# Two transfers in flight instead of three: a landing wait ahead of each weight transfer in an eight-core decoder block

## The chip, the cores and the metric

The kernel runs on the 8 cores of one Trainium2 chip. Each core computes 64 of the 512 tokens and reads all weights itself; no data passes between cores. The metric is the device time of the slowest core, in microseconds (us), median of several runs.

## What is computed

One layer of a decoder block on x of 512 tokens by 2048 channels, in float32. Cut to the products that read weights:

```python
h = rmsnorm(x, mix_pre_g)
proj = h @ w_in                                   # 2048 x 7168
a = a_val * sigmoid(a_gate); a = depthwise_conv(a, 31 taps); a = silu(layernorm(a))
y_a = a @ w_a_out                                 # 1024 x 2048
mixed = einsum(pooled, pool_w)                    # 4 groups of 256 x 256
y_b = (mixed * pool_scale) @ w_b_out              # 1024 x 2048
x = x + rmsnorm((g_a * y_a + g_b * y_b) @ w_o, mix_post_g)
up = depthwise_conv(rmsnorm(x, ffn_pre_g) @ w_up, 3 taps)   # 2048 x 11264
x = x + rmsnorm((gelu(u_gate) * u_val) @ w_down, ffn_post_g)  # 5632 x 2048
e = (p @ w_ple) * sigmoid(x @ w_ple_gate)         # 2048 x 2048
x = x + rmsnorm(e, ple_post_g)
```

## The kernel before

**The weights are the stream.** Each core streams some 252 MB of weights once from memory through a ring of five slots, `raw` (`RAW_SLOTS`), of 2048 KB each. `UNITS` (the list in the head of the program) sets their order: twenty units of `w_in` (numbers 0 to 19), then one unit `pool_w` (1024 KB, number 20, called `U_POOL`), four of `w_b_out`, the other eight gate units of `w_in`, four of `w_a_out`, eight of `w_o`, 44 of `w_up` and 22 of `w_down` interleaved, `U_PLE` (1536 KB of `w_ple`), then the last stage, which the change calls the gate: `U_GATE`, one whole unit of `w_ple_gate`, seven more units of it (`U_GATE + 1` to `LAST`) in two pieces of 1024 KB each, and `U_PLE_END`, two pieces of 256 KB at the very end. `PIECES` lists which units go in pieces.

**Who issues.** SyncE's queue (SP) issues all weight transfers, in the order of `UNITS`, and does nothing else between the load of x and the store of the output. Each transfer covers 128 partitions and is spread over the core's 16 DMA engines; each engine works off its own share in the order of issue, and each adds 1 to the transfer's semaphore, so 16 means landed in full. Whole units count on `raw_in[s]`, one semaphore per slot `s`; each piece has a semaphore of its own, `piece_in[u][i]`.

**When it issues.** Before unit `u` SP waits for one thing: that TensorE has used both halves of unit `u - 5`, the last owner of the slot (`halves_used`, L393 to L403). The first five units wait for nothing.

**Who takes the data.** Each 2048-column half of a unit is rounded by ScalarE into `hi` (L808, group `hi<-raw`), then VectorE puts the rest into `low` in place (L1123, `low<-raw,hi`), and TensorE multiplies both (helper lines L477, L479, L647, L759). ScalarE waits for the landing, VectorE for ScalarE, TensorE for both; TensorE's last product of a half frees it. `pool_w`, `w_b_out` and `w_ple` are read by TensorE directly.

Of the kernel before, what the change touches and what calls it, by code (L numbers as in the profile page):

```python
# [60 lines left out]
RAW_SLOTS = 5  # L61
# [30 lines left out]
U_GATE = len(UNITS)  # L92
# [110 lines left out]
def build(nc, x_rows, columns, consts, p_t, w, gains, out):  # L203
    ctx = ExitStack()
    with ctx:  # L205
# [117 lines left out]
        def pe_out(i):  # L323

            rows, _, a, b = E_PARTS[i]
            return ps[rows, (5, 6, 7, 5)[i], 0:b - a]
# [11 lines left out]
        raw_in = [sem(f"raw_in{s}") for s in range(RAW_SLOTS)]  # L338
        x_in = [sem(f"x_in{i}") for i in range(2)]
        par_in, con_in, p_in, out_done = (sem(n) for n in ("par_in", "con_in", "p_in", "out_done"))  # L340
        piece_in = {u: [sem(f"piece_in{u}_{i}") for i in range(len(parts))] for u, parts in PIECES.items()}
# [28 lines left out]
        def used(u, h=1):  # L370

            return 2 * u + h + 1
# [9 lines left out]
        @body.sync  # L382
        def _(sp):
            for i in range(2):
                part = slice(i * D // 2, (i + 1) * D // 2)
                sp.dma_start(resid[0:ROWS, part], x_rows[:, part]).then_inc(x_in[i], 16)
            for u, (name, *at) in enumerate(UNITS):

                if u >= RAW_SLOTS:
                    sp.wait_ge(halves_used, used(u - RAW_SLOTS))  # L390
                s, src = u % RAW_SLOTS, w[name]
                if name == "pool_w":
                    sp.dma_start(raw[:, s, 0:HALF], src).then_inc(raw_in[s], 16)  # L393
                    continue
                for i in at:
                    src = src[i]
                if u in PIECES:
                    for i, part in enumerate(PIECES[u]):
                        part = slice(*part)
                        sp.dma_start(raw[:, s, part], src[:, part]).then_inc(piece_in[u][i], 16)  # L400
                    continue
                part = slice(0, PLE_LATE if u == U_PLE else UNIT)
                sp.dma_start(raw[:, s, part], src[:, part]).then_inc(raw_in[s], 16)  # L403
            for pair in range(PAIRS):
                sp.wait_ge(y_ready, pair + 1)
                sp.dma_start(block(out, 2 * pair), x_pair(pair)[LOWER]).then_inc(out_done, 16)
            sp.wait_ge(out_done, 16 * NG)
# [386 lines left out]
        def _(act):  # L794
# [234 lines left out]
            def f_high(j):  # L1029
# [4 lines left out]
                f(f_st[:, j % (LAG + 1), :, 0], ff[:], ACT.Copy).then_inc(f_hi_ready, 1)  # L1034

            gate_end = {g + 1: j for j, (g, _) in enumerate(U_UP)}
            val_end = {v + 1: j for j, (_, v) in enumerate(U_UP)}
            for u in range(U_UP[0][0] + 2, U_PLE):
                for h in range(2):
# [466 lines left out]
```

## Time and profile before

| what | us |
|---|---|
| median of 3 runs | 764.52 |
| lowest and highest of them | 764.18 and 764.97 |
| the profiled execution, its own time | 766.76 |
| its span (slowest core, core 3) | 764.9 |
| spans of the eight cores | 759.4 to 764.9 |
| TensorE, VectorE, ScalarE busy on core 3 | 689.4, 632.8, 566.7 |
| weights read | 251.67 MB on SP's queue |

The span runs from the first to the last instruction of a core; the profiled execution's own time is 1.9 us more. Times of each core are counted from its own first instruction. In a view of stretches, "DMA share" is the mean busy share of the core's 16 DMA engines, so one engine alone busy gives 0.06.

### The profile page before, as it was taken

The page shows a single profiled execution, that of the slowest core. Times are in us where ns is not written, and L with a number is a line of the kernel's source. Part 1 is how long each engine was busy: PE and PEld are TensorE (multiplying, and loading weights), DVE is VectorE, ACT ScalarE, POOL GpSimd, SP SyncE. Part 2 cuts the span into 40 slices and gives each one's busy share as a digit, 9 for nine tenths or more (in the row PEclk, how much of TensorE's full clock was granted, in tenths as well). Part 3 has the DMA queues.
Part 4 walks back from the last instruction along what each step waited for, and adds up shares of the span by engine and source line. Part 5 has one row for each costly group of instructions (what it writes and reads, how often), then busy time and mean ns, then how long its engine had stood idle before and what let it go on. Part 6 is the DMA issues. An engine that isn't in the chain of part 4 may idle for free. (4 is left out here: it accounts for less than half of the span.)

```text
span 764.9 us, 7574 instructions; the slowest of 8 cores (759.4 to 764.9 us)
## 1 busy us (share of the span) xinstructions
PE 689.4 (90%) x2826; PEld 418.9 (55%) x2826; DVE 632.8 (83%) x668; ACT 566.7 (74%) x651; POOL 18.8 (2%) x27
## 2 busy tenths in 40 slices
PE   1999999999999998999999999898889798978975
PEld 1666654534545554555656565555455455554655
DVE  2778889699879979978788888977787888887886
ACT  2867999765796868877767677866776776766884
POOL 0000000000000000500000000000000000000011
PEclk9999999999999999888888888999999999999986
DMA  9999999999999999999999999999999999999981
GB/s 285 335 344 347 338 344 338 342 344 343 338 342 348 345 344 339 341 344 337 340 342 344 342 333 349 337 332 348 338 341 335 344 344 345 342 341 341 337 291 31
DMA packets 19476, 253.13 MB, mean 331 GB/s; under 512 B 2248, under 2 KB 2248, under 8 KB 3184
## 3 DMA queue, kind: packets, MB, share of 16 engines
q1 hardware_dynamic: 18960, 251.67, 96.2%
q10 hardware_dynamic: 304, 0.60, 0.3%
q8 instruction: 22, 0.36, 0.2%
q0 software_dynamic: 176, 0.38, 0.2%
q14 instruction: 14, 0.11, 0.0%
HBM read 252.12 MB, written 0.52 MB: 330 GB/s over the span
## 5 line engine op out<-in xcount | busy, mean ns | idle before, releaser
L1123 DVE TENSOR_TENSOR low<-raw,hi 128x2048 fp32r<-128x2048 f32 (+1 forms) x230 | 514.5, 2264 | 98.5 <-ACT hi L808 96.9
L808 ACT ACTIVATE hi<-raw 128x2048 fp32r<-128x2048 f32 (+1 forms) x230 | 425.9, 1885 | 80.0 <-DMA raw<-w_up 30.1
L477 PE MATMUL ps<-hi,x_hi 128*66 128x512 f32 x348 | 144.9, 416 | 0.8 <-ACT hi L808 0.8
L479 PE MATMUL ps<-hi,x_lo 128*66 128x512 f32 x348 | 144.1, 414 | 0.0
L477 PE MATMUL ps<-low,x_hi 128*66 128x512 f32 x348 | 100.8, 414 | 3.8 <-DVE low L1123 3.7
L477 PE MATMUL ps<-hi,xg_hi 128*66 128x512 f32 (+1 forms) x224 | 90.2, 403 | 4.7 <-ACT hi L808 4.6
L479 PE MATMUL ps<-hi,xg_lo 128*66 128x512 f32 (+1 forms) x224 | 89.1, 398 | 0.0
L647 PE MATMUL ps<-low,f_st 128*128 128x512 f32 x176 | 54.2, 432 | 26.2 <-DVE low L1123 25.9
L477 PEld LDWEIGHTS ps<-low,x_hi 128*66 128x66 f32 x348 | 49.9, 146 | 42.1 <-DVE low L1123 8.8
L477 PEld LDWEIGHTS ps<-hi,x_hi 128*66 128x66 f32 x348 | 50.8, 146 | 36.2 <-ACT hi L808 2.8
L479 PEld LDWEIGHTS ps<-hi,x_lo 128*66 128x66 f32 x348 | 50.9, 146 | 33.6 <-issue 0.7
L477 PE MATMUL ps<-low,xg_hi 128*66 128x512 f32 (+1 forms) x224 | 62.5, 400 | 6.0 <-DVE low L1123 5.2
L647 PEld LDWEIGHTS ps<-low,f_st 128*128 128x128 f32 x176 | 33.1, 202 | 44.1 <-DVE low L1123 38.7
L647 PE MATMUL ps<-hi,f_st 128*128 128x512 f32 x176 | 52.4, 423 | 3.4 <-ACT hi L808 3.2
L477 PEld LDWEIGHTS ps<-low,xg_hi 128*66 128x66 f32 (+1 forms) x224 | 31.0, 148 | 32.2 <-DVE low L1123 17.8
L477 PEld LDWEIGHTS ps<-hi,xg_hi 128*66 128x66 f32 (+1 forms) x224 | 33.3, 149 | 26.1 <-ACT hi L808 8.1
L479 PEld LDWEIGHTS ps<-hi,xg_lo 128*66 128x66 f32 (+1 forms) x224 | 33.4, 149 | 17.8 <-issue 0.3
L896 ACT ACTIVATE product<-a_t,par 128x66 f32<-128x66 f32 x152 | 39.6, 341 | 4.2 <-DVE conv L1171 3.8
L647 PEld LDWEIGHTS ps<-hi,f_st 128*128 128x128 f32 x176 | 34.5, 203 | 13.3 <-ACT hi L808 4.5
L1006 ACT ACTIVATE stage<-ps,rstd 66x512 f32<-66x512 f32 x22 | 14.8, 675 | 30.3 <-PE ps L477 30.3
L495 PE MATMUL ps<-raw,mixed 128*66 128x512 f32 x64 | 27.7, 593 | 1.1 <-issue 1.1
L477 PE MATMUL ps<-hi,m_hi 128*66 128x512 f32 x64 | 25.4, 397 | 0.0
(167 smaller groups left out, 527.3 us busy)
## 6 DMA issues: line engine op xcount, KB each, us to landing
raw<-w_up SPq DMA_DIRECT2D x44, 2048.0 KB, 18.4
raw<-w_in SPq DMA_DIRECT2D x28, 2048.0 KB, 21.7
raw<-w_down SPq DMA_DIRECT2D x22, 2048.0 KB, 20.6
raw<-w_o SPq DMA_DIRECT2D x8, 2048.0 KB, 17.9
raw<-w_ple_gate SPq DMA_DIRECT2D x14, 1024.0 KB, 20.3
raw<-w_b_out SPq DMA_DIRECT2D x4, 2048.0 KB, 18.9
raw<-w_a_out SPq DMA_DIRECT2D x4, 2048.0 KB, 18.1
raw<-w_ple_gate SPq DMA_DIRECT2D x1, 2048.0 KB, 20.6
```

Of the source, the lines that this page charges most:

```text
L477: mm = pe.matmul(o, x_hi[:, first + k, 0:rows], cols, start=is_hi and first + k == 0, stop=not is_hi and first + k == chunks - 1)
L479: pe.matmul(o, x_lo[:, first + k, 0:rows], cols, start=False, stop=False)
L495: mm = pe.matmul(ps[0:NEAR, bank], x_st[:, k, EXT - NEAR:], raw[:, u % RAW_SLOTS, k * W:(k + 1) * W], start=k == 0, stop=k == HC - 1)
L647: mm = pe.matmul(ps[:, banks[b]], x_st(k), part[:, i * W:(i + 1) * W], start=is_hi and k == 0, stop=not is_hi and k == chunks - 1)
L808: f(hi[:, q % HI_SLOTS, a:b], raw[:, u % RAW_SLOTS, h * HALF + a:h * HALF + b], ACT.Copy).then_inc(hi_ready, 1)
L896: f(product[:, n % PRODUCTS, q], a_t[:, c, k:k + NEAR], ACT.Identity, scale=param(C_CAW + k * HC + c)).then_inc(product_ready, 1)
L1006: f(stage[0:NEAR, 2 * (j % 2) + side], ps[0:NEAR, up_bank(j, side)], ACT.Identity, scale=rstd[0:NEAR, R_X2:R_X2 + 1]).then_inc(up_ready, 1)
L1123: dve.tensor_tensor(low[:, u % RAW_SLOTS, part], raw[:, u % RAW_SLOTS, part], as_f32(hi[:, q % HI_SLOTS, a:b]), ALU.subtract).then_inc(lo_ ...
```

## The change

SP gets a second wait ahead of a transfer. In the list of units: unit `u` (from number 2 on) is issued only once unit `u - 2` has landed in full. `pool_w` itself gets no such wait, and neither does the first of the units in pieces, `U_GATE + 1`. From `U_GATE + 2` on, each piece waits until the piece three before it has landed; where that lies in `U_GATE`, which is whole, it waits for the whole unit. The wait for the slot stays and comes first. Nothing else changes: sizes, order, slots and all work of the other engines are the same.

```diff
                 if u in PIECES:
                     for i, part in enumerate(PIECES[u]):
                         part = slice(*part)
+                        if u > U_GATE + 1:
+                            n = 2 * (u - U_GATE) + i - 3
+                            sp.wait_ge(piece_in[U_GATE + n // 2][n % 2] if n > 1 else raw_in[U_GATE % RAW_SLOTS], 16 if n > 1 else 16 * (U_GATE // RAW_SLOTS + 1))
                         sp.dma_start(raw[:, s, part], src[:, part]).then_inc(piece_in[u][i], 16)
                     continue
+                if u >= 2:
+                    sp.wait_ge(raw_in[(u - 2) % RAW_SLOTS], 16 * ((u - 2) // RAW_SLOTS + 1))
                 part = slice(0, PLE_LATE if u == U_PLE else UNIT)
                 sp.dma_start(raw[:, s, part], src[:, part]).then_inc(raw_in[s], 16)
```

No instruction changes its place. On SP's queue, the last stage of the changed program reads so (each row a transfer, in brackets what it waits for; `piece_in113_1` is the second piece of unit 113, which is `U_GATE + 1`; `raw_in2` here is `U_GATE`'s landing):

```order
L408 DMA raw<-w_ple 128x3072 [waits raw_in4,halves_used]
L408 DMA raw<-w_ple_gate 128x4096 [waits raw_in0,halves_used]
L403 DMA raw<-w_ple_gate 128x2048 [waits halves_used]
L403 DMA raw<-w_ple_gate 128x2048
L403 DMA raw<-w_ple_gate 128x2048 [waits raw_in2,halves_used]
L403 DMA raw<-w_ple_gate 128x2048 [waits piece_in113_0]
L403 DMA raw<-w_ple_gate 128x2048 [waits piece_in113_1,halves_used]
L403 DMA raw<-w_ple_gate 128x2048 [waits piece_in114_0]
```

Before, the same rows carry only the waits for `halves_used`.

## Rows read from the trace of the kernel before

**Rows 1.** The page: the span in 40 slices, then the DMA queue
```profile
PE   1999999999999998999999999898889798978975
...
DMA  9999999999999999999999999999999999999981
GB/s 285 335 344 347 338 344 338 342 344 343 338 342 348 345 344 339 341 344 337 340 342 344 342 333 349 337 332 348 338 341 335 344 344 345 342 341 341 337 291 31
...
q1 hardware_dynamic: 18960, 251.67, 96.2%
```
**Rows 2.** Waits of SP's queue: who it waited for, us in total, times, longest
```profile
SPq L403 <- PE ps L477: 501.3, 83, 21.7
SPq L403 <- PE ps L647: 104.9, 19, 8.6
```
**Rows 3.** The page: DMA issues, xcount, KB each, median us from issue to landing
```profile
raw<-w_up SPq DMA_DIRECT2D x44, 2048.0 KB, 18.4
raw<-w_in SPq DMA_DIRECT2D x28, 2048.0 KB, 21.7
...
raw<-w_ple_gate SPq DMA_DIRECT2D x14, 1024.0 KB, 20.3
```
**Rows 4.** L403, issue to landing in us over its 112 transfers
```profile
DMA to landing us min/median/max: 12.0/19.3/37.0
```
**Rows 5.** The chain that ended last, in order of time: start us, us, what
```profile
634.85 22.41 DMA raw<-w_up
...
671.18 22.73 DMA raw<-w_down
...
720.32 19.50 DMA raw<-w_ple_gate
739.83 0.02 issue
```
**Rows 6.** Stretches of core 3: PE, PEld, DVE, ACT, POOL busy, PEclk, DMA share, GB/s
```profile
300.00:540.00 240.00, 229.46 (x926) 142.96 (x926) 205.11 (x217) 180.42 (x179) 9.63 (x12) 0.86 1.00 341
```
**Rows 7.** The same columns, end of the stream, core 3
```profile
740.00:742.00 2.00, 1.31 (x6) 0.76 (x5) 1.32 (x2) 1.82 (x1) 2.00 (x1) 0.81 0.89 315
742.00:744.00 2.00, 1.64 (x11) 1.33 (x9) 2.00 (x1) 1.59 (x2) 0.33 (x1) 0.81 0.39 157
744.00:746.00 2.00, 1.47 (x11) 1.47 (x12) 2.00 (x3) 1.93 (x3) 0.00 (x0) 0.81 0.13 54
746.00:748.00 2.00, 2.00 (x18) 2.00 (x17) 2.00 (x3) 1.71 (x3) 0.00 (x0) 0.81 0.06 24
```
**Rows 8.** The same columns, end of the stream, core 7
```profile
742.00:744.00 2.00, 1.98 (x13) 1.77 (x14) 1.44 (x2) 1.98 (x4) 0.00 (x0) 0.81 0.93 371
744.00:746.00 2.00, 2.00 (x15) 2.00 (x16) 2.00 (x3) 2.00 (x4) 0.00 (x0) 0.81 0.49 191
746.00:748.00 2.00, 1.64 (x12) 1.43 (x11) 2.00 (x3) 1.95 (x4) 0.00 (x0) 0.81 0.05 18
```
**Rows 9.** ScalarE in order of time, core 3: start us, us, what, idle before
```profile
721.31 1.92 ACT L808 ACTIVATE hi<-raw 128x2048 fp32r<-128x2048 f32 x1 [1.05 <-DMA raw<-w_ple_gate]
...
730.81 1.92 ACT L808 ACTIVATE hi<-raw 128x2048 fp32r<-128x2048 f32 x1 [1.26 <-DMA raw<-w_ple_gate]
```
**Rows 10.** The same of core 7, the same two pieces
```profile
719.61 1.92 ACT L808 ACTIVATE hi<-raw 128x2048 fp32r<-128x2048 f32 x1 [1.32 <-DMA raw<-w_ple_gate]
...
728.31 1.92 ACT L808 ACTIVATE hi<-raw 128x2048 fp32r<-128x2048 f32 x1 [0.99 <-DMA raw<-w_ple_gate]
```
**Rows 11.** Cores: us from the first to the last instruction, granted clock
```profile
core 1: 762.3 us, clock 0.931
...
core 3: 764.9 us, clock 0.937
...
core 7: 763.0 us, clock 0.935
```
**Rows 12.** SP in order of time: the store of the output
```profile
761.01 1.16 SPq L406 DMA_DIRECT2D out<-resid  x2
```
**Rows 13.** Stretches of core 3 around the store's first bytes, columns of group 6
```profile
761.50:762.00 0.50, 0.00 (x0) 0.00 (x0) 0.15 (x1) 0.00 (x0) 0.00 (x0) 0.50 0.00 0
762.00:762.20 0.20, 0.00 (x0) 0.00 (x0) 0.00 (x0) 0.00 (x0) 0.00 (x0) 0.50 0.06 20
```
**Rows 14.** The page, DMA issues: the store, us to landing
```profile
out<-resid SPq DMA_DIRECT2D x2, 128.0 KB, 2.5
```

## The prediction

> **What bounds the kernel now.** I read the page's slices first: the DMA line stands at 9 in the first 38 slices, and the GB/s line under it between 332 and 349 from the second slice to the 38th [rows 1]. In a long stretch of the middle the share is 1.00 at 341 GB/s [rows 6]. TensorE is as full in the slices, but its wait lies elsewhere: the chain that ended last goes through transfers of 19 to 23 us each, with 14 and 26 us of engine work between the three shown [rows 5]. So the stream of weights sets the pace, and the pace is one unit of 2048 KB (2.097 MB) in 2.097 / 0.341 = 6.15 us, one piece of 1024 KB in 3.07 us.
>
> Next the queue that issues. SP waits for TensorE almost all the time: 501.3 us and 104.9 us, over 100 waits [rows 2]. That looks like a stream held up by the engines, and it isn't: what SP waits to issue lies behind others. From issue to landing a unit takes 18.4 to 21.7 us [rows 3], that is 18.4 / 6.15 = 3.0 to 3.5 units in flight, and never less than 12.0 us or 2 units [rows 4]. A wait of SP costs nothing while the DMA engines have work in hand. Five slots turn in 5 x 6.15 = 30.8 us, so a slot is given back some 30.8 - 18.4 = 12.4 us after its landing.
>
> Last the end of the stream, where one sees how far the 16 DMA engines are apart. On core 3, the slowest, the share is already 0.89 from 740 to 742 us, 0.39 and 0.13 after that, and 0.06, one engine of 16, from 746 to 748 [rows 7]. On core 7 it holds 0.93 to 744 us and is down to 0.05 after 746 [rows 8]. Core 3 had moved most of its bytes first and yet takes its pieces last: ScalarE begins the same two pieces at 721.31 and 730.81 on core 3, at 719.61 and 728.31 on core 7, each time as the landing releases it [rows 9, 10]. A transfer counts as landed when the slowest engine has its share in, and on core 3 one engine trails the field by several us. That is its 764.9 us against 763.0 on core 7 and 762.3 on core 1 [rows 11].
>
> **What the change does to the queue.** The wait for the slot is nearly always over when the new one ends: a slot comes free 18.4 us ahead of its unit's landing, the unit two back lands 2 x 6.15 = 12.3 us ahead. So the new wait is the last at nearly every unit, issue to landing falls from 18.4 to about 12.3 us, and in the last stage from 20.3 us [rows 3] to 3 x 3.07 = 9.2 us. The two waits and the issue itself lie on SP's queue, behind which only further transfers stand; the store comes long after. Cost of the instructions: none.
>
> **Does an engine run dry?** The slowest engine never: when unit u - 2 has landed, it has the whole of u - 1 before it, 6.15 us. An engine that is ahead by S has 6.15 - S left, and the next unit's bytes start only after the issue. How long that takes is seen at the store, on empty engines: issued at 761.01, no traffic in the stretch to 762.0, the first in 762.0 to 762.2 [rows 12, 13], so 1.0 to 1.2 us; I take 1.1, and 0.1 for SP's own release. From above, that start is bounded by the store's 2.5 us to landing [rows 14], less the 0.3 us of its bytes: 2.2 us. An engine idles, then, when it leads by more than 6.15 - 1.2 = 4.9 us (by the upper bound 3.9). The same holds with pieces: three back leaves two, 6.15 us. From the first engine done to the last, core 7 shows at the end a spread of some 4 us (0.93 before 744, over by 748), core 3 of 7 to 8 us (0.89 from 740, over after 748) [rows 7, 8]. So on cores like 7 and 1 the gate hardly ever binds, and on core 3 it holds back the leaders late in the run.
>
> The Trainium skill, DMA: Bandwidth & Descriptors, Latency and other measured facts, gives HBM access as 0.2 us on average and 2 us at high load. By it the start would be up to 1.8 us longer than on an empty memory and the lead from which an engine idles 3.1 us, which would touch every core; no row here shows a start under load, and the sum goes by the bounds above.
>
> **Is idle time lost?** With all engines at work the mean is 341 GB/s over 1.00, 21 GB/s for an engine. When only one is left it moves 24 / 0.06, taken as 1 of 16: 24 GB/s; at share 0.13 it is 54 / (0.13 x 16) = 26, at 0.39 157 / (0.39 x 16) = 25 [rows 6, 7]. Each engine goes a fifth faster when others are idle: they share a limit, and what a leader leaves the laggard can take. So holding back leaders doesn't slow the stream, and draws the last engine in. The same limit is the rule of the Trainium skill, HBM Reference, Specifications: two cores share a memory domain of some 716 GB/s, so about 358 each; the 341 measured here stand 5% under it, and the trace agrees that it is a shared limit.
>
> **The sum.** On core 3 the spread of 7 to 8 us is cut to about 4.9. With the bytes over at the same mean, the last landing moves by a bit more than the difference in trail, 2 to 3 us, to about that of core 7. Core 3 ends at 762 to 763 us in place of 764.9. The slowest is then core 7 with 763.0 [rows 11], plus a small loss: after `pool_w` (half a unit, 3.07 us) the next unit is issued with only 3.07 us left on the slowest engine, and one that leads by 3 us runs dry for 3 + 1.2 - 3.07 = 1.1 us; the mean engine, ahead by half of that, hardly at all. `U_PLE` (1536 KB, 4.6 us) leaves more. Together I put 0.3 us, 0 to 1.0. Sum for the profiled execution: 766.76 - (764.9 - 763.3) = 765.2.
>
> That execution is 2.24 us above the median of 764.52, and core 3's excess over core 7 is 1.9 us of span. If the trailing engine belongs to that execution alone, the runs that are timed have nothing to win, and the change gives 764.52 + 0.3 = 764.8. If it is in all of them, they get the 1.6 us: 762.9. The median fits the first better (763.0 of core 7 plus the 1.9 around the span is 764.9, nearly the median), but not cleanly. I take a value between, nearer the first: **764.0 us**, which is no change within what a measurement of this kernel can tell, 0.2% or 1.5 us.
>
> **Rivals.** (a) *The trailing engine is in every run, and more cores have one.* Then the slowest core of each run wins its whole trail over what core 7 shows: 1.6 to 2.5 us, 762.0 to 762.9. For it: core 3's end [rows 7, 9]. Against: the median stands below the profiled execution by just this much. (b) *Slower: the idle time is not handed over.* Its place is every issue, its price the idle time of the leaders. If the start takes 2.2 us under load, engines leading by over 3.9 us idle at most units; a quarter of the engines idle 0.2 us at each of 126 transfers are 0.05 us a transfer, 6 us in all, if no engine gains by it: 770. With a start of 1.2 us only the leaders over 4.9 us idle, a quarter of that, 1.6 us: 766.1. It decides from the point where the leads under way are mostly above the threshold, and where the mean GB/s falls below 341. Against it: the faster packets at the stream's end. (c) *The change does nothing*, because the slot wait is still last. For it: issue to landing is as low as 12.0 us in places [rows 4]; there the new wait adds nothing. Against: the median of 19.3. It gives 764.5, inside the forecast. (d) *The stream itself gets faster with fewer transfers outstanding.* An engine alone moves 24 to 26 GB/s, so 16 could do about 400; of the gap to 341 some may be due to the leaders' requests. No row ties it to the number in flight, since each engine works off one queue; 1% would be 7 us: 757.
>
> **How the numbers follow.** Forecast, with (c): 0.47, with 763.0 to 766.0 as its own range. (a) 0.27. (d) 0.06. (b) 0.20, half of it under 767. The range leaves out (d) and the far half of (b), and a little of (a): 761.8 to 767.0. Faster by over 0.2% (under 763.0): 0.33. Within: 0.47. Slower (over 766.0): 0.20.
>
> **What the changed profile would show.** Issue to landing of `w_up` at 12 to 13 us and of the pieces at 9 to 10 shows that the gate is on; SP's waits are then mostly for DMA landings, not TensorE. The share of the middle stays at 0.98 or more and the rate at 340 to 343 GB/s; a share of 0.95 with the rate unchanged shows that idle time is handed over, a rate under 339 is rival (b), over 344 rival (d). At the end no core keeps a share of 0.06 to 0.13 for 4 us; from the first fall of the share to zero takes 5 us or less on every core. ScalarE's gaps before the pieces stay, as the landings still set the pace. The prediction is wrong if the rate in the middle moves by more than 1%, or if the wait for landings lets TensorE run out of halves earlier in the run.

## The result and the profile after

| | median us | runs |
|---|---|---|
| before | 764.52 (764.18 to 764.97) | 5 |
| changed | 768.24 (766.79 to 769.83) | 6 |

In some executions the cores of one die are granted a lower clock and the time is some 20 us longer; all medians and ratios in this document leave these out, and one earlier set of the last four kernels below, in which every execution of the kernel before ran so (780.7 to 785.9 us), compares nothing.

The ratio of the changed kernel to the one before is 1.0045, with a 95% interval of 1.0031 to 1.0059: 3.4 us slower, where 764.0 us was forecast with a range up to 767.0. The profiled execution took 769.34 us, with 767.5 us on the slowest core, now core 4.

The page of the changed kernel: the slices, and the DMA issues with their us from issue to landing.

```profile
DMA  8999999999999999999999999999999999999992
GB/s 259 339 336 342 338 338 332 285 339 338 338 344 341 343 342 340 345 341 340 328 345 345 336 339 344 340 346 333 340 340 342 342 335 342 343 346 326 343 342 76
...
raw<-w_up SPq DMA_DIRECT2D x44, 2048.0 KB, 12.3
raw<-w_in SPq DMA_DIRECT2D x28, 2048.0 KB, 12.5
...
raw<-w_ple_gate SPq DMA_DIRECT2D x14, 1024.0 KB, 9.2
```

The gate is on as foreseen: 12.3 us in place of 18.4, 9.2 in place of 20.3 [rows 3]. SP's queue now waits for landings, not for TensorE [rows 2]; its waits, by who it waited for, us in total, times, longest:

```profile
SPq L406 <- DMA raw<-w_up: 255.4, 44, 6.7
SPq L406 <- DMA raw<-w_in: 146.4, 24, 11.6
...
SPq L408 <- PE ps L482: 1.5, 6, 0.4
```

And the GB/s line has a hole that [rows 1] doesn't have: 285 in the eighth slice, from 134 to 153 us. The stretches of the changed kernel's core 4 there (columns as in [rows 6], the last two are DMA share and GB/s):

```profile
125.00:135.00 10.00, 9.90 (x43) 5.42 (x41) 10.00 (x14) 9.07 (x19) 0.00 (x0) 1.00 0.98 341
135.00:145.00 10.00, 9.95 (x45) 5.83 (x45) 9.45 (x15) 6.71 (x14) 0.00 (x0) 1.00 0.81 256
145.00:155.00 10.00, 8.92 (x43) 5.05 (x43) 4.63 (x20) 8.11 (x34) 0.00 (x0) 1.00 1.00 311
...
305.00:735.00 430.00, 383.73 (x1599) 231.54 (x1599) 364.53 (x369) 321.00 (x312) 9.71 (x13) 0.97 1.00 340
```

The same stretches of the kernel before, core 3:

```profile
135.00:145.00 10.00, 9.80 (x59) 6.92 (x57) 6.45 (x10) 5.70 (x15) 0.00 (x0) 1.00 0.99 342
145.00:155.00 10.00, 8.92 (x23) 2.99 (x23) 6.27 (x26) 8.61 (x36) 0.00 (x0) 1.00 1.00 342
```

In twenty microseconds core 4 moves 2.56 + 3.11 = 5.67 MB where core 3 of the kernel before moved 6.84. The missing 1.17 MB are 3.4 us at 342 GB/s, which is as much as the whole loss. The stretch has two parts: a true gap (share 0.81), and then ten microseconds with all engines busy at only 311. After that the rate is 340 to the end. This is the place of the unit behind `pool_w`.

The hole isn't the same on all cores. Core 5 issues the unit 1.2 us ahead of core 4. Its issue and its stretches, and under them those of core 4:

```profile
134.56 15.37 SPq L408 DMA_DIRECT2D raw<-w_b_out  x4
135.00:138.00 3.00, 3.00 (x15) 1.74 (x14) 2.93 (x6) 3.00 (x6) 0.00 (x0) 1.00 0.91 287
138.00:141.00 3.00, 2.93 (x13) 1.52 (x12) 2.87 (x3) 2.22 (x5) 0.00 (x0) 1.00 1.04 437
```

```profile
135.77 18.05 SPq L408 DMA_DIRECT2D raw<-w_b_out  x4
135.00:138.00 3.00, 3.00 (x14) 1.79 (x14) 2.97 (x5) 3.00 (x6) 0.00 (x0) 1.00 0.38 158
138.00:141.00 3.00, 2.95 (x14) 1.52 (x13) 2.96 (x5) 3.00 (x8) 0.00 (x0) 1.00 1.07 311
```

The same is seen in each of the pairs 0 and 1, 2 and 3, 4 and 5, 6 and 7, here and in the kernel with that one wait alone (below). On the core of a pair that issues first, the new bytes move 0.9 to 1.1 us after the issue, and for three microseconds it then moves 393 to 437 GB/s. On the other they move only 1.7 to 2.2 us after it, at 298 to 347. In this profile the cores that issue first (0, 3, 5, 6) average 314 to 329 GB/s from 135 to 155 us, the second ones (1, 2, 4, 7) 284 to 288; at 342 GB/s that is 1.2 and 3.3 us of stream lost. Their spans are 762.1 to 764.4 us and 764.5 to 767.5, so the slowest core is one that issued second. How much of that is the hole isn't shown, as the spans of a pair differ by 1.0 to 3.7 us in the profile before too. From 144 to 153 us both cores of every pair are slow, at 284 to 322 GB/s.

The other half of the forecast is seen at the end of the stream. Core 4 after the change:

```profile
748.00:750.00 2.00, 2.00 (x17) 2.00 (x17) 2.00 (x4) 1.56 (x2) 0.00 (x0) 0.81 0.99 388
750.00:752.00 2.00, 2.00 (x15) 1.81 (x15) 2.00 (x2) 1.95 (x4) 0.00 (x0) 0.81 0.41 157
752.00:754.00 2.00, 1.52 (x11) 1.30 (x10) 1.94 (x4) 2.00 (x4) 1.17 (x1) 0.81 0.00 0
```

From full share to nothing takes 2 us here, and up to 5 us on the other cores, where core 3 took 8 before [rows 7]. The engines are nearer together. What that wins is small against the hole.

### The profile page after: what moved, and what is told of

Its sections match the earlier page's. It is cut to its first block, busy times and chain, and to the rows that moved or that the text cites. A ratio compares the mean times of both kernels' runs of the same rounds, so it can differ in the third digit from the quotient of the medians.

```text
span 767.5 us, 7688 instructions; the slowest of 8 cores (762.1 to 767.5 us)
## 1 busy us (share of the span) xinstructions
PE 678.3 (88%) x2826; PEld 405.3 (53%) x2826; DVE 632.9 (82%) x668; ACT 567.8 (74%) x651; POOL 18.4 (2%) x27
## 4 chain that ended last, share of the span: by engine, by line
DMA 73%; PE 14%; DVE 7%; ACT 3%; issue 2%; SPq 0%; DVEq 0%; ACTq 0%
DMA raw<-w_up 26%; DMA raw<-w_in 20%; DMA raw<-w_down 16%; PE ps L482 8%; DMA raw<-w_ple_gate 6%; DVE low L1128 5%; PE ps L484 4%; DMA raw<-w_a_out 3%; ACT hi L813 2%; DMA raw<-w_b_out 2%; PE ps L652 0%; PE ps L507 0%; DVE conv L1176 0%; PE ps L764 0%; ACT product L901 0%
## 5 line engine op out<-in xcount | busy, mean ns | idle before, releaser
L482 PE MATMUL ps<-hi,x_hi 128*66 128x512 f32 x348 | 139.9, 402 | 0.2 <-ACT hi L813 0.2
L484 PE MATMUL ps<-hi,x_lo 128*66 128x512 f32 x348 | 138.6, 398 | 0.0
L482 PE MATMUL ps<-low,x_hi 128*66 128x512 f32 x348 | 95.9, 397 | 5.8 <-DVE low L1128 5.5
L482 PEld LDWEIGHTS ps<-low,x_hi 128*66 128x66 f32 x348 | 46.0, 137 | 44.5 <-DVE low L1128 15.6
L482 PEld LDWEIGHTS ps<-hi,x_hi 128*66 128x66 f32 x348 | 48.3, 139 | 34.1 <-issue 2.2
L484 PEld LDWEIGHTS ps<-hi,x_lo 128*66 128x66 f32 x348 | 48.3, 139 | 32.0 <-issue 1.5
L652 PEld LDWEIGHTS ps<-low,f_st 128*128 128x128 f32 x176 | 30.6, 193 | 57.0 <-DVE low L1128 52.6
L652 PE MATMUL ps<-hi,f_st 128*128 128x512 f32 x176 | 50.4, 409 | 1.7 <-ACT hi L813 1.6
L652 PEld LDWEIGHTS ps<-hi,f_st 128*128 128x128 f32 x176 | 32.1, 192 | 11.9 <-ACT hi L813 2.9
L484 PE MATMUL ps<-hi,m_lo 128*66 128x512 f32 x64 | 25.2, 393 | 0.0
## 6 DMA issues: line engine op xcount, KB each, us to landing
raw<-w_up SPq DMA_DIRECT2D x44, 2048.0 KB, 12.3
```

What stands on the lines that cost most here:

```text
L482: mm = pe.matmul(o, x_hi[:, first + k, 0:rows], cols, start=is_hi and first + k == 0, stop=not is_hi and first + k == chunks - 1)
L484: pe.matmul(o, x_lo[:, first + k, 0:rows], cols, start=False, stop=False)
L652: mm = pe.matmul(ps[:, banks[b]], x_st(k), part[:, i * W:(i + 1) * W], start=is_hi and k == 0, stop=not is_hi and k == chunks - 1)
```

## Experiments

Two theories. **A**: the loss has one place, the wait behind the half unit, where fewer bytes are in hand than a round trip takes. **B**: it is spread over all waits, as idle time of leading engines that nobody takes over.

### The changed kernel without the wait behind `pool_w`

```diff
-                if u >= 2:
+                if u >= 2 and u != U_POOL + 1:
```

> The changed kernel, but the unit right behind the half unit pool_w is issued as before, without the landing wait. Theory A (the loss has one place: at that unit only 3.07 us of bytes are in hand, less than the round trip from a landing to the next unit's first bytes): the stream keeps its 340 GB/s between 135 and 155 us, no core loses more than 0.5 us there, and the time is 764.5 to 765.5 us, within 0.2% of before, ratio 1.000 to 1.001. Theory B (the loss is spread over all 126 waits, as idle time of leading engines that nobody takes over): only 1 us at most comes back, 767 to 768 us, ratio 1.003 to 1.0045.

Measured: 764.13 us, ratio 1.0007 (0.9997 to 1.0017), which is A's ratio; B asked for 1.003 or more. The profiled execution of this kernel, core 3, has no hole:

```profile
135.00:145.00 10.00, 9.95 (x43) 5.49 (x42) 9.93 (x15) 7.42 (x16) 0.00 (x0) 1.00 1.02 346
145.00:155.00 10.00, 8.92 (x47) 5.47 (x46) 4.22 (x19) 7.50 (x31) 0.00 (x0) 1.00 0.99 339
```

### That one wait alone

```diff
+                if u == U_POOL + 1:
+                    sp.wait_ge(raw_in[(u - 2) % RAW_SLOTS], 16 * ((u - 2) // RAW_SLOTS + 1))
                 part = slice(0, PLE_LATE if u == U_PLE else UNIT)
```

> The kernel before with one single wait added: the unit behind pool_w is issued once the unit two back has landed. Theory A: the whole loss from one wait, a dip of the DMA share for 3 us at 136 us and slower packets for some 10 us after it, 3 to 4 us in all: 767.5 to 768.5 us. Theory B: one wait of 126 costs nothing that can be measured, 764.6 to 765.0 us.

Measured: 767.57 us (4 executions), ratio 1.005 (1.0033 to 1.0067). One wait in the kernel before gives all of the change's loss. Its slowest core, core 5, is again the second of its pair. SP issues the unit at 135.04, and the stretches around it read

```profile
135.04 8.90 SPq L405 DMA_DIRECT2D raw<-w_b_out  x4
```

```profile
134.00:135.00 1.00, 1.00 (x7) 0.55 (x5) 1.00 (x1) 1.00 (x5) 0.00 (x0) 1.00 0.62 262
135.00:136.00 1.00, 1.00 (x6) 0.61 (x5) 1.00 (x1) 1.00 (x2) 0.00 (x0) 1.00 0.27 115
136.00:137.00 1.00, 1.00 (x6) 0.53 (x5) 0.93 (x5) 1.00 (x1) 0.00 (x0) 1.00 0.17 74
137.00:138.00 1.00, 1.00 (x6) 0.47 (x4) 1.00 (x3) 1.00 (x5) 0.00 (x0) 1.00 0.87 262
138.00:145.00 7.00, 6.75 (x38) 4.34 (x36) 5.38 (x8) 3.70 (x8) 0.00 (x0) 1.00 1.00 317
145.00:155.00 10.00, 8.92 (x31) 4.07 (x31) 4.63 (x20) 8.80 (x38) 0.00 (x0) 0.83 0.98 306
```

Finer, around the first bytes of the new unit:

```profile
136.80:137.20 0.40, 0.40 (x3) 0.14 (x1) 0.37 (x3) 0.40 (x2) 0.00 (x0) 1.00 0.00 0
137.20:138.00 0.80, 0.80 (x5) 0.47 (x4) 0.80 (x2) 0.80 (x5) 0.00 (x0) 1.00 1.08 328
```

At the very moment the wait ends, the share is already down, to 0.27 in the next microsecond: most engines have finished not only unit 19 but `pool_w` too. The new unit's bytes move from 137.2 on, 2.2 us after the issue. Missing shares from 134 to 138 sum to 0.38 + 0.73 + 0.83 + 0.13 = 2.1 us of idle time of the mean engine; in bytes, 0.71 MB instead of 1.37, that is 1.9 us at 342 GB/s. Then come 17 us at 317 and 306 instead of 342, which lose another 7 x 0.07 + 10 x 0.11 = 1.6 us. Together 3.5 us, and the medians differ by 767.57 - 763.66 (before, same set) = 3.9, the ratio by 3.8.

### Nothing in hand, twenty times

```diff
+                if 60 <= u < 80:
+                    sp.wait_ge(raw_in[(u - 1) % RAW_SLOTS], 16 * ((u - 1) // RAW_SLOTS + 1))
                 part = slice(0, PLE_LATE if u == U_PLE else UNIT)
```

> The kernel before, with twenty units in the middle (60 to 79) issued only once the unit right before has landed, so nothing is in hand at the issue. It measures the round trip under load: from landing to landing a unit then takes 6.15 us plus the round trip R, less what the spread of the engines and faster packets give back. With the prediction's 1.2 us: 7.4 us a unit and 25 us in all, 790 us. With the 3 us that theory A takes from the gap behind pool_w: 9 us a unit, 60 us in all, 825 us.

Measured: 809.95 us in a single execution, 46 us over before or 2.3 us a unit, between the two expectations. On core 3, while this goes on, from issue to landing, then the stretches during and just behind it:

```profile
DMA to landing us min/median/max: 7.6/8.2/8.6
```

```profile
380.00:535.00 155.00, 118.22 (x436) 66.85 (x436) 97.28 (x94) 82.01 (x74) 0.00 (x0) 0.90 0.68 256
541.00:553.00 12.00, 8.16 (x33) 4.66 (x32) 5.19 (x3) 5.56 (x4) 0.00 (x0) 0.86 0.99 315
560.00:620.00 60.00, 50.98 (x207) 31.12 (x206) 49.87 (x48) 42.05 (x38) 0.00 (x0) 0.94 1.00 341
```

A unit takes 2.097 MB / 256 GB/s = 8.2 us, of which the mean engine stands idle 0.32 x 8.2 = 2.6 us. That is the round trip under load and the time by which the mean engine is done ahead of the last one. The round trip alone, from the last bytes moved over landing, release and issue to the first bytes of the next, is the time in which nothing moves. One of these gaps on core 3, and SP's issue in it:

```profile
428.20:430.20 2.00, 1.06 (x4) 0.67 (x4) 1.22 (x2) 0.92 (x1) 0.00 (x0) 1.00 0.00 0
```

```profile
429.29 0.33 SPq L405 DMA_DIRECT2D raw<-w_up  x1
```

Over the 65 gaps of all cores from 400 to 470 us, read in steps of 0.1 us, the median is 1.8 us (1.2 to 2.6): 0.9 us from the last bytes to the issue, and 0.9 from the issue to the first bytes (0.8 to 1.7). The prediction took 1.2 us for the whole, 1.1 of it for the second part, which it had about right, and 0.1 for the first, which takes nine times that. The slow stretch behind a restart is there again: 315 at full share for some 12 us, then 341, and the seven other cores show it too.

### The waits of the last stage alone

The changed kernel without the two lines in front of the whole units:

```diff
-                if u >= 2:
-                    sp.wait_ge(raw_in[(u - 2) % RAW_SLOTS], 16 * ((u - 2) // RAW_SLOTS + 1))
                 part = slice(0, PLE_LATE if u == U_PLE else UNIT)
```

> The kernel before, with the waits of the last stage alone (a piece waits for the piece three back), none in the units before. Theory A: the leading engines are held back there for a few us, the bytes are over at the same mean, and the last engine's trail falls from up to 8 us to about 3: 763.5 to 764.6 us, ratio 0.998 to 1.000. Theory B: the idle time of the leaders is lost to the stream, the mean engine ends 1 us later or more and the time is 765 to 766 us.

Measured: 762.41 us, ratio 0.9985 (0.9976 to 0.9995). The same kernel again, in another set on another chip:

> The last stage alone once more, with three pieces back: 0.9975 to 0.9995 of before if the gain of 0.15% is real, within 0.1% of 1 if it was chance. On this chip it is the measure for the other three.

Measured there: 763.07 us, ratio 1.000 (0.999 to 1.001). So at best a gain of 0.15%, and the second set doesn't confirm it, though the intervals overlap. The engines do end nearer together; core 3 of the first of these:

```profile
742.00:744.00 2.00, 1.86 (x16) 1.66 (x15) 2.00 (x3) 1.98 (x4) 0.00 (x0) 1.00 0.94 372
744.00:746.00 2.00, 1.70 (x13) 1.57 (x14) 1.98 (x3) 1.98 (x3) 0.00 (x0) 1.00 0.08 30
```

Before, this core was at 0.39 and 0.13 in these two stretches and one engine went on to 748 [rows 7]. Holding the leaders back costs nothing that shows in the time. Whether the others take all that the leaders leave isn't settled: from 706 to 740 us the eight cores of this profile average 334 GB/s, against 340 before, both at a share of 0.99.

### Half a unit in hand, fourteen times

The last stage alone, with the piece two back:

```diff
-                            n = 2 * (u - U_GATE) + i - 3
-                            sp.wait_ge(piece_in[U_GATE + n // 2][n % 2] if n > 1 else raw_in[U_GATE % RAW_SLOTS], 16 if n > 1 else 16 * (U_GATE // RAW_SLOTS + 1))
+                            n = 2 * (u - U_GATE) + i - 2
+                            sp.wait_ge(piece_in[U_GATE + n // 2][n % 2], 16)
```

> The last stage alone, with the piece two back in place of three: only one piece, 3.07 us, is in hand at an issue, as behind pool_w, but at 14 issues in a row. Theory A: a lead of 1 us and a round trip of 2.2 us just fit into 3.07, so each issue costs 0.2 to 0.5 us, 3 to 7 us in all: ratio 1.002 to 1.008. If each issue cost what the one behind pool_w does (4 us): 1.07. If 3.07 us in hand were enough: 0.9985, as with three back.

Measured: 765.76 us, ratio 1.0032 (1.002 to 1.0045), 2.7 us more than with three back in the same set (763.07), 0.2 us for each wait. Its slowest core, core 1, in the last stage, and under it core 0 of the kernel with three back, from the same set:

```profile
706.00:740.00 34.00, 28.88 (x93) 19.06 (x94) 27.05 (x16) 24.04 (x22) 1.26 (x1) 0.83 0.91 287
```

```profile
706.00:740.00 34.00, 29.86 (x113) 18.97 (x111) 31.68 (x23) 29.43 (x30) 2.03 (x1) 1.00 0.98 340
```

With 3.07 us in hand the share is 0.91 and the rate 287 GB/s on this core. It is the lowest of the eight, and the one under it the highest of its kernel. The means over all eight cores are 305 and 332 GB/s, and 34 x 27 / 332 = 2.8 us is what the time shows. It is far from 4 us a wait. That fits engines which the first waits have brought together, for which 3.07 us then nearly lasts; their leads at each wait were not read.

### Three back for whole units, and two back from `w_up` on

```diff
-                if u >= 2:
-                    sp.wait_ge(raw_in[(u - 2) % RAW_SLOTS], 16 * ((u - 2) // RAW_SLOTS + 1))
+                if u >= 3:
+                    sp.wait_ge(raw_in[(u - 3) % RAW_SLOTS], 16 * ((u - 3) // RAW_SLOTS + 1))
```

> The changed kernel with its waits loosened by one: units wait for the unit three back, the last stage as before for the piece three back. Behind pool_w there are then 9.2 us of bytes in hand, everywhere else 12.3 us. Theory A (a wait costs only where the bytes in hand are less than the lead of an engine plus a round trip of some 2 us): no gap anywhere, and the last stage draws the engines together: ratio 0.998 to 0.9995 of before, like the last stage alone. Theory B (any landing wait costs by itself, by SP's later issue): ratio 1.001 or more.

Measured: 762.50 us, ratio 0.9991 (0.998 to 1.0003). SP does wait for landings here, on core 1 for instance

```profile
SPq L406 <- DMA raw<-w_up: 220.3, 44, 6.8
```

Over a hundred landing waits cost nothing that can be measured: a wait doesn't cost by itself. Issue to landing of `w_up` is 18.1 us here, hardly less than the 18.4 before [rows 3], so what is in hand is nearly unchanged.

```diff
-                if u >= 2:
+                if u >= U_UP[0][0]:
```

> The changed kernel's waits only from the first unit of w_up on (unit 45), so neither the first units nor the one behind pool_w wait. Theory A: the mean of the engines loses some 1 us from 45 to the last stage, and the last stage has little left to draw in: ratio 0.999 to 1.0005. Theory B (the remaining 0.2% between the last stage alone and the changed kernel without the wait behind pool_w lies in the first 45 units): 0.9985.

Measured: 763.76 us, ratio 1.0015 (0.9996 to 1.0034). The interval holds A's upper numbers and not B's 0.9985, but is too wide to say how the small rest is shared between the first 45 units and the others.

## Why the prediction was wrong

**What bounds the kernel, and what the gate does to the queue: right.** Issue to landing fell to 12.3 and 9.2 us, as worked out, and SP's waits went over to landings.

**The trail of the last engine: right in kind.** It was forecast that leaders are held back at no cost to the rate and that the last engine is drawn in. The spread at the end fell from 8 us to 2 on the slowest cores, tighter than the 4.9 forecast. A round trip of 1.8 us gives 6.15 - 1.8 = 4.3, so not all of this is explained. The rate of the long stretch from 305 to 735 us is 340 or 341 on all cores, 340 to 343 before. But the win was worth little in time: the last stage alone gives 0.9985 in one set and 1.000 in the other.

**The step that failed: the term for the unit behind `pool_w`,** put at 0.3 us with bounds of 0 and 1.0. It measured 3.5 us by the stretches of the slowest core and 0.5% by the ratio. Three things in it were off.

First, the round trip. I took 1.1 us from issue to first bytes, from the store on empty engines, and 0.1 for all that lies between a landing and the issue; the upper bound of 2.2 us entered rival (b) for full units, but not this term. Under load the issue comes 0.9 us after the last bytes, and the next bytes 0.9 us after the issue. And behind `pool_w`, on the core of a pair that issues second, the next bytes came 1.7 to 2.2 us after it. On core 5 of the one wait alone this makes some 0.9 + 2.2 = 3.1 us (an estimate, with the 0.9 of the third experiment), as much as the 3.07 us in hand. That core therefore lost about the whole lead of each engine.

Second, the lead of the mean engine, 1.5 us in the prediction. With 3.1 us for the round trip, the 2.1 us of idle share say that it was some 2.1 us (an estimate as well). With the prediction's lead the same round trip would have cost 1.5 us, so most of the gap comes from the round trip.

Third, the slow stretch behind the gap, 1.6 us of the 3.5, was in no term; no row of the kernel before could show it, because its engines never restart in the middle.

The sentence on the Trainium skill, DMA: Bandwidth & Descriptors, Latency and other measured facts, with 2 us for a memory access at high load, would have brought the lead from which an engine idles to an estimated 3.1 us. The median round trip of 1.8 us gives 6.15 - 1.8 = 4.3, nearer to the prediction's 4.9; with the 3.1 us of the second core of a pair it is 6.15 - 3.1 = 3.1, and there the trace agrees in size.

Where the bounds of a round trip are this far apart and a place has only 3.07 us in hand, the term should have been worked out at each of them: a mean engine that leads by 1.5 us doesn't idle at a round trip of 1.2 us, and idles 0.7 us at one of 2.3, the prediction's upper bound with SP's 0.1.

**The rivals.** (b) had the sign and the size (768.2 lies in its 766.1 to 770), but not the place: it spread the loss over all issues. Without the one wait, the other waits cost 0.07%, which is not clear of nothing. (a), the larger win, fell. (c) fell with the first profile. (d), a faster stream, fell: the long stretch runs at 340 or 341. The shared limit, which the prediction read from the engines of one core, seems to lie between the two cores of a pair: with the one wait alone, core 0 moves 410 GB/s from 135.0 to 136.5 us while core 1 moves 76.

**What stays open.** Why a stream that restarts runs at 305 to 317 GB/s for 10 to 17 us with all engines busy isn't settled. It was seen after the gap in the changed kernel, in the one wait alone and in the twenty units with nothing in hand, and not where the wait was taken out. The other core of the pair doesn't take the bytes, as it is slow at the same time. Whether it comes from the engines, or the cores, going in step was not tried. Nor was it tried whether a core that issues second would lose less if its neighbour didn't wait. The rest of about 0.2% between the changed kernel without the one wait (1.0007) and the last stage alone (0.9985, 1.000) is within what the sets differ by.

## What to carry to other kernels

A limit on transfers in flight has to be counted in bytes, not in transfers: look for the smallest transfer in the stream, and ask whether what is in hand behind it, less the lead of the mean DMA engine, outlasts a round trip under load. A transfer on empty queues shows only the half of that round trip behind the issue, and no neighbour; make one stretch of the kernel issue with nothing in hand and read the whole there. Look at all cores: the one of a pair that issued second lost 3.3 us of stream, its neighbour 1.2. Engines that drift apart look like a loss at the end of the trace, but pulling them together won 0.15% in one set and nothing in the other.

## What the runs showed that was not expected

- The round trip under load: 1.8 us in the median, half of it ahead of the issue. From issue to first bytes it is 0.9 us, against 1.1 us for the store on empty engines [rows 12, 13].
- Two neighbouring cores that wait at the same time don't lose the same: the first is back 0.9 to 1.1 us after its issue and runs at 393 to 437 GB/s for a few microseconds, the second only after 1.7 to 2.2 us.
- The price of a gap goes on behind it: 315, 317 and 306 GB/s at a share of 0.98 to 1.00 for 10 to 17 us, against 341 otherwise.
- One wait with 3.07 us in hand costs 0.5%, in the middle of the run; fourteen in a row with the same amount, in the last stage, cost 0.3% together.
